# Sample attention over a paged latent cache: four pages in four column groups of TensorE, with its buffers laid in the room of the weight splits

## What was changed

The scores of four pages go to four 32-row strips of one PSUM bank, so that page j of a round is computed in columns 32j to 32j+31 of TensorE; the 16 heads are padded to 32 with zeros. The products of probabilities and pages are laid out in the same way, and a last matmul with the matrix `sel` adds the four strips. The softmax works on 128 partitions instead of 16; its maximum and its sum are combined over the four strips. Two pages' rotary keys are transposed at once. ScalarE copies the even transposed pages, VectorE the odd ones, into a buffer for all eight pages, which lies in the room of `hi`; a third page buffer lies in the room of `lo`. So the chunks C_UV to C_UV+3 are split after the sample attention instead of during the key up-projection. The pages of the first sample are requested ahead of the value chunks, those of the second when the latent queries are done.

```diff
@@ buffers
+        qlat = sb("qlat", [P, LT, NB, 32], F32, mid_at)
+        qrz = sb("qrz", [P, 2, NB, 32], F32, mid_at + 6144)
+        cpage_h = sb("cpage_h", [P, 2, PAGES, LORA], F32, h_at)
+        cpage_l = sb("cpage_l", [P, PAGES, LORA], F32, lo_at)
+        ctp = sb("ctp", [P, PAGES, LT, P], F32, hi_at)
+        krp = sb("krp", [P, 2, 2, P], F32, mla_at + 6144)
...
@@ page transfers
+            def pages(b):
+                if b >= 3:
+                    sp.wait_ge(s.s_out, b - 2)
+                for g in range(PAGES):
...
+            pages(0)
+            for u in range(8):
+                chunk(C_UV + u, rows4(I["w_uv"].rearrange("c h d -> c (h d)"), 0, 256 * u))
+            sp.wait_ge(s.ql_done, H)
+            pages(1)
+            sp.wait_ge(s.chunk_used, C_UV)
+            for b in range(2, NB):
+                pages(b)
@@ ScalarE (act)
             for u in range(8):
-                split(C_UK + 4 + u)
+                if u < 4:
+                    split(C_UK + 4 + u)
...
+            for b in range(NB):
+                page_copy(b, 0)
+                if b:
+                    sample_exp(b - 1)
+                page_copy(b, 2)
+                key_copy(b, 0)
+                page_copy(b, 4)
+                page_copy(b, 6)
+                key_copy(b, 1)
+                if b:
+                    sample_turned(b - 1)
+            sample_exp(NB - 1)
+            act.wait_ge(s.s_scored, NB)
+            split(C_UV)
+            sample_turned(NB - 1)
+            split(C_UV + 1)
@@ VectorE (dve)
+            def sample_max(b):
...
+                dve.wait_ge(s.s_scored, b + 1)
+                step(dve.tensor_tensor(own_s[:, :], mis[0][0:32, 2 * P:2 * P + NB],
+                                       kc[0:32, K_OWN + NB * b:K_OWN + NB * b + NB], ALU.add))
+                step(dve.tensor_reduce(pmax[:, :], mis[0][:, 0:2 * P], AX.X, ALU.max))
+                after(1)
+                step(dve.tensor_reduce(gmax[:, 4:5], own_s[:, :], AX.X, ALU.max))
+                after(2)
+                for j in range(4):
+                    step(dve.tensor_copy(gmax[:, j:j + 1], pmax[32 * j:32 * j + 32, :]))
+                after(7)
+                step(dve.tensor_reduce(gmax[:, 5:6], gmax[:, 0:5], AX.X, ALU.max))
+                after(8)
+                for j in range(4):
+                    step(dve.tensor_scalar(nmax[32 * j:32 * j + 32, :], gmax[:, 5:6], -ATTN_SCALE, None, ALU.mult))
...
+            for b in range(NB):
+                if b:
+                    sample_max(b - 1)
+                if b >= 2:
+                    latent_out(b - 2)
+                for g in range(1, PAGES, 2):
+                    page_copy(b, g)
+                if b:
+                    sample_inverse(b - 1)
+                    sample_scale(b - 1)
@@ TensorE (pe)
+            def turn_round(b, r):
+                for j in range(4):
+                    g = 4 * r + j
+                    n = PAGES * b + g
+                    pe.wait_ge(s.page_in[b % 3][g], 32 * (b // 3 + 1))
+                    if n >= 3:
+                        copied(pe, n - 3)
                     for k in range(LT):
...
+                        last = pe.transpose(acc[n % 3][:, P * k:P * k + P], page_rows(b, g)[:, P * k:P * k + P], ident)
+                    last.then_inc(s.pg_turned, 1)
...
+            def score_round(b, r):
+                copied(pe, PAGES * b + 4 * r + 2)
+                copied(pe, PAGES * b + 4 * r + 3)
+                pe.wait_ge(s.kr_copied, 2 * b + r + 1)
+                for k in range(LT):
+                    for j in range(4):
+                        pe.matmul(mis[0][32 * j:32 * j + 32, P * r:P * r + P], qlat[:, k, b, :],
+                                  ctp[:, 4 * r + j, k, :], start=k == 0, stop=False)
+                for j in range(4):
+                    pe.matmul(mis[0][32 * j:32 * j + 32, P * r:P * r + P], qrz[:, j % 2, b, :],
+                              krp[:, r, j // 2, :], start=False, stop=True)
...
+            def attend(b):
+                pe.wait_ge(s.s_pT, 2 * b + 2)
+                pe.wait_ge(s.s_inv, 2 * b + 1)
+                for r in range(2):
+                    for j in range(4):
+                        pe.matmul(mis[3][32 * j:32 * j + 32, :], probT[:, r, 32 * j:32 * j + 32],
+                                  page_rows(b, 4 * r + j), start=r == 0, stop=r == 1 and j > 0)
+                pe.matmul(mis[3][0:32, :], probT_own[:, :], cnew[:, :], start=False, stop=True).then_inc(s.s_out, 1)
...
+            for b in range(NB):
+                turn_round(b, 0)
+                turn_round(b, 1)
+                if b:
+                    turn_probs(b - 1)
+                score_round(b, 0)
+                if b:
+                    attend(b - 1)
+                score_round(b, 1)
+                score_own(b)
+                if b:
+                    combine(b - 1)
...
-            value_pair(0)
-            sample_step(0, NB, False, True)
-            pe.wait_ge(s.ol_ready, NB)
...
+            turn_probs(NB - 1)
+            value_pair(0)
+            attend(NB - 1)
             scores(0)
+            combine(NB - 1)
```

More of the change, by code:

```diff
@@ L158, in build @@
         raw = sb("raw", [P, RAW, 4, 256], F32)
+        hi_at = at[0]
         hi = sb("hi", [P, SPLIT, 4, 256], F32R)
+        lo_at = at[0]
         lo = sb("lo", [P, SPLIT, 4, 256], F32R)
@@ new lines, in build @@
+        ptab = sb("ptab", [1, NB * PAGES], I32, mid_at + 8192)
+        olh = sb("olh", [P, LT, H, NB], F32R, mid_at)
+        oll = sb("oll", [P, LT, H, NB], F32R, mid_at + 2048)
+        olat = sb("olat", [P, LT, H, NB], F32, rg_at)
+        small_at = rg_at + 2048
+        stats = sb("stats", [P, 16], F32, small_at)
+        own_s = sb("own_s", [32, NB], F32, small_at + 64)
+        gmax = sb("gmax", [32, 8], F32, small_at + 96)
+        pmax = sb("pmax", [P, 1], F32, small_at + 128)
+        nmax = sb("nmax", [P, 1], F32, small_at + 160)
@@ new lines, in build @@
+        psum2 = sb("psum2", [P, 2], F32, small_at + 192)
+        rsum = sb("rsum", [P, 2], F32, small_at + 224)
+        sel = sb("sel", [P, 32], F32, small_at + 256)
+        same = sb("same", [P, 4, 32], F32, small_at + 384)
+        kn = sb("kn", [P, H, S], F32, f_at)
+        cpage_h = sb("cpage_h", [P, 2, PAGES, LORA], F32, h_at)
+        cpage_l = sb("cpage_l", [P, PAGES, LORA], F32, lo_at)
+        ctp = sb("ctp", [P, PAGES, LT, P], F32, hi_at)
+        kpage = sb("kpage", [P, 3, PAGES, ROPE], F32, mla_at)
@@ L255, in build @@
+        krp = sb("krp", [P, 2, 2, P], F32, mla_at + 6144)
+        prob_s = sb("prob_s", [P, 2 * P + NB], F32, pt_at)
+        probT = sb("probT", [P, 2, P], F32, pt_at + 1056)
+        probT_own = sb("probT_own", [NB, 32], F32, pt_at + 2080)
+        sout = sb("sout", [P, LORA], F32, pt_at + 2208)
+        assert (2208 + 2048) // 4 <= PT_FF + FF_ROWS * FT
         Vs = sb("Vs", [P, 2, 2, 256], F32, mla_at)
@@ L333, in build @@
         s.pg_turned = sem("pg_turned")
-        s.pg_c = sem("pg_c")
-        s.pg_k = sem("pg_k")
-        s.qb_ready = sem("qb_ready")
+        s.q_zero = sem("q_zero")
+        s.pg_even = sem("pg_even")
+        s.pg_odd = sem("pg_odd")
+        s.kr_turned = sem("kr_turned")
+        s.kr_copied = sem("kr_copied")
+        s.sel_step = sem("sel_step")
         s.s_scored = sem("s_scored")
@@ L339, in build @@
         s.s_exp = sem("s_exp")
+        s.s_sum = sem("s_sum")
+        s.s_inv = sem("s_inv")
         s.s_norm = sem("s_norm")
@@ L361, in build @@
         s.gw_loaded = [sem(f"gw_loaded{n}") for n in range(2)]
-        s.page_in = [[sem(f"page_in{n}_{g}") for g in range(4)] for n in range(4)]
+        s.page_in = [[sem(f"page_in{n}_{g}") for g in range(PAGES)] for n in range(3)]
         s.mid_sent = [sem(f"mid_sent{n}") for n in range(4)]
@@ L459, in build, with page_rows, copied @@
                 r += m
+        def page_rows(b, g):
+            n = b % 3
+            return cpage_l[:, g, :] if n == 2 else cpage_h[:, n, g, :]
+        def copied(engine, n):
+            engine.wait_ge((s.pg_even, s.pg_odd)[n % 2], n // 2 + 1)
         @block.sync
@@ L534, in _ @@
                 chunk(C_UK + u, rows4(I["w_uk"].rearrange("c h d -> c (h d)"), 0, 256 * u))
-            for u in range(8):
-                chunk(C_UV + u, rows4(I["w_uv"].rearrange("c h d -> c (h d)"), 0, 256 * u))
+            kcache = I["cache_k_rope"]
+            ccache = I["cache_kv_latent"]
+            def pages(b):
+                if b >= 3:
+                    sp.wait_ge(s.s_out, b - 2)
+                for g in range(PAGES):
+                    page = sp.value_load(ptab[0:1, PAGES * b + g:PAGES * b + g + 1], min_val=0, max_val=PHYS - 1)
+                    sp.dma_start(page_rows(b, g), ccache[ds(page, 1), :, :].rearrange("a k c -> k (a c)"))\
+                        .then_inc(s.page_in[b % 3][g], 16)
+                    sp.dma_start(kpage[:, b % 3, g, :], kcache[ds(page, 1), :, :].rearrange("a k c -> k (a c)"))\
```

(212 more changed lines are left out.)

29 lines of the change are left out of this document (3 added, 26 removed).

## The computation

```python
# 16 heads, latent 512, rotary 64, 8 pages of 128 keys for each of 8 samples, all f32
c_past = cache_kv_latent[page_table].reshape(dbsz, -1, KV_LORA)
kr_past = cache_k_rope[page_table].reshape(dbsz, -1, ROPE_DIM)

def sample_attention(q_lat, q_rope, c_new, kr_new, c_past, kr_past):
    t = q_lat.shape[1]                     # 1
    past = c_past.shape[1]                 # 1024
    s_past = (jnp.einsum('bqhc,bkc->bhqk', q_lat, c_past)
              + jnp.einsum('bqhr,bkr->bhqk', q_rope, kr_past)) * ATTN_SCALE
    s_new = (jnp.einsum('bqhc,bkc->bhqk', q_lat, c_new)
             + jnp.einsum('bqhr,bkr->bhqk', q_rope, kr_new)) * ATTN_SCALE
    ...
    p = jax.nn.softmax(jnp.concatenate([s_past, s_new], axis=-1), axis=-1)
    return (jnp.einsum('bhqk,bkc->bqhc', p[..., :past], c_past)
            + jnp.einsum('bhqk,bkc->bqhc', p[..., past:], c_new))
```

## Where the time went without the edit

| | us |
|---|---|
| median of 3 runs | 2783.23 |
| lowest, highest | 2783.04, 2788.47 |
| span of the profiled execution | 2787.2 |
| TensorE busy | 2630.7 (94%) |
| VectorE busy | 1648.2 (59%) |
| ScalarE busy | 1121.7 (40%) |

### Its profile

The page is one execution under the profiler, slowest core; times in us unless marked ns, Lnnn a source line. Parts: engine busy times, 40 slices in busy tenths (PEclk is TensorE's granted clock), DMA queues, the critical chain, the costliest instruction groups (busy, mean ns, idle before and its releaser), DMA issues.

```text
span 2787.2 us, 54670 instructions
## 1 busy us (share of the span) xinstructions
PE 2630.7 (94%) x20425; PEld 2488.0 (89%) x20425; DVE 1648.2 (59%) x2583; ACT 1121.7 (40%) x1531; POOL 252.7 (9%) x337
## 2 busy tenths in 40 slices
PE   5988979999999999997889999996999999999998
PEld 5988979999999999997886556896999999999997
DVE  5889567654666466648642214448665566556655
ACT  4366344443443344435423222334443344334433
POOL 1043130000000000022300000022000000000012
PEclk9999989999999999998989999998999999999999
DMA  6534535555555555553413330152555555555552
GB/s 202 182 126 147 187 121 159 181 183 180 180 180 182 180 177 180 181 168 108 120 55 110 94 106 17 64 179 96 185 180 180 179 179 180 183 176 179 180 185 75
DMA packets 435802, 425.46 MB, mean 153 GB/s; under 512 B 37308, under 2 KB 424468, under 8 KB 435432
## 3 DMA queue, kind: packets, MB, share of 16 engines
q1 hardware_dynamic: 432088, 415.63, 47.8%
q0 software_dynamic: 3200, 6.06, 0.7%
q10 hardware_dynamic: 432, 2.66, 0.3%
HBM read 420.86 MB, written 3.95 MB: 152 GB/s over the span
## 4 chain that ended last, share of the span: by engine, by line
PE 85%; DVE 8%; issue 3%; POOL 2%; ACT 1%; SPq 0%; DMA 0%; DVEq 0%; POOLq 0%; ACTq 0%
PE acc L1513 24%; PE acc L1514 24%; PE acc L1515 24%; PE mis L1750 2%; PE mis L1772 2%; DVE lo L1002 2%; DVE f L1224 2%; DVE ssum L1014 1%; PE acc L1740 1%; PE mis L1751 1%; ACT hi L693 1%; PE mis L1821 1%; DVE xnl L1031 1%; PE mis L1820 1%; POOL aa L614 0%
## 5 line engine op out<-in xcount | busy, mean ns | idle before, releaser
L1002 DVE TENSOR_TENSOR lo<-raw,hi 128x1024 fp32r<-128x1024 f32 x752 | 908.4, 1224 | 830.0 <-ACT hi L693 829.1
L693 ACT ACTIVATE hi<-raw 128x1024 fp32r<-128x1024 f32 x752 | 786.2, 1055 | 930.8 <-PE acc L1515 928.7
L1513 PE MATMUL acc<-xnh,hi 128*128 128x264 f32 x3664 | 1057.3, 289 | 65.7 <-issue 29.8
L1515 PE MATMUL acc<-xnh,lo 128*128 128x264 f32 x3664 | 1053.3, 287 | 0.0
L1514 PE MATMUL acc<-xnl,hi 128*128 128x264 f32 x3664 | 1051.7, 287 | 0.0
L1513 PEld LDWEIGHTS acc<-xnh,hi 128*128 128x128 f32 x3664 | 703.9, 192 | 71.6 <-issue 47.0
L1514 PEld LDWEIGHTS acc<-xnl,hi 128*128 128x128 f32 x3664 | 703.8, 192 | 0.4
L1515 PEld LDWEIGHTS acc<-xnh,lo 128*128 128x128 f32 x3664 | 699.3, 191 | 0.0
L1513 PE MATMUL acc<-hh,hi 128*128 128x264 f32 x2112 | 602.3, 285 | 0.0
L1515 PE MATMUL acc<-hh,lo 128*128 128x264 f32 x2112 | 602.2, 285 | 0.0
L1514 PE MATMUL acc<-hl,hi 128*128 128x264 f32 x2112 | 601.1, 285 | 0.0
(11 more groups left out here) (292 smaller groups left out, 2242.6 us busy)
## 6 DMA issues: line engine op xcount, KB each, us to landing
raw<-in_w_ffn_g SPq DMA_DIRECT2D x192, 512.0 KB, 4.5
raw<-in_w_ffn_u SPq DMA_DIRECT2D x192, 512.0 KB, 4.3
raw<-in_w_ffn_d SPq DMA_DIRECT2D x192, 512.0 KB, 3.7
raw<-in_w_rg_in SPq DMA_DIRECT2D x64, 512.0 KB, 5.1
raw<-in_w_rg_o SPq DMA_DIRECT2D x32, 512.0 KB, 4.6
cpage<-in_cache_kv_latent SPq DMA_DIRECT2D x64, 256.0 KB, 2.5
raw<-in_w_mla_o SPq DMA_DIRECT2D x32, 512.0 KB, 3.4
raw<-in_w_dkv SPq DMA_DIRECT2D x8, 512.0 KB, 4.6
```

The costliest lines, as they stand in the source:

```text
L693: act.activation(hi[:, c % SPLIT, :, 0:n], raw[:, c % RAW, :, 0:n], ACT.Copy).then_inc(s.hi_ready, 1)
L1002: dve.tensor_tensor(lo[:, c % SPLIT, :, 0:n], raw[:, c % RAW, :, 0:n], hi[:, c % SPLIT, :, 0:n].bitcast(F32), ALU.subtract).then_inc(s.lo_ ...
L1513: pe.matmul(out, wh, xh, start=start, stop=False)
L1515: return pe.matmul(out, wl, xh, start=False, stop=stop)
```

## Expected

TensorE was taken to set the pace in sample attention: 113 us from column groups less 20 us for transfers, softmax chain and later splits gives 93 us off 2783.23 us, predicted 2690 us, range 2665 to 2765.

## On the chip

New time over old: 0.964, so faster.

The median after is 2686.01 us (2685.32 to 2686.58, 3 runs) against 2783.23 us before; the ratio is 0.964, with a 95% interval of 0.9622 to 0.9657.

A forecast was written before the change was run, and what follows sets the result against it.

The forecast's parts named there:

- The term of 113 us: Sample attention on TensorE: with four column groups side by side, 150.9 us of scores and products shrink to about 38 us.
- The limit on the step: Sample attention: 14.4 us a sample remain on TensorE; page transfers, eight pages issued in 13.7 us, a second limit close behind.
- The 20 us taken off: Deducted from 113 us: page transfers, softmax chain ahead of VectorE's page copies (one to two us a sample), later value-weight splits.
- The early request of the first sample's pages: Page transfers: loading them earlier gives little, because the second sample's pages begin only once the latent queries are done.
- The way to the other side: Sample attention: column groups run one after another, 150.9 us stay, chain and splits add some 10 us, 2793 us; one in five.
- The clock: TensorE: idle-ridden, at a lower granted clock, it would eat part of the gain; no size or chance given.

## Looking back

### Why the forecast was right, and where its reasons were not

**The main cause is that TensorE works in four column groups at the same time.** Shown: with the same instructions, transfers and copies, but all scores and products of seven samples in one column group (whose sample output is then not the reference's), the kernel took 2751.2 us instead of 2686.0, 65 us more. Set against the kernel before as measured beside each of them, the one-group kernel gains 36.4 us and the kernel after 97.2, which makes it 61. So some 61 to 65 of the 97 us gained come from the column groups. Sixteen product instructions (512 columns each) take 1.83 us in four groups and 6.96 us in one, a factor of 3.8; a round of forty score instructions takes 1.11 and 4.39 us, a factor of 4.0. The Trainium skill, TensorEngine Tiling (Array Packing), Theoretical Speedup, gives up to 4x where a small dimension, here that of the stationary columns, is at most 32; the trace agrees.

**The term of 113 us.** The forecast let 150.9 us of scores and products shrink to about 38 us; they shrank to 41.4 us. The size was right, but not all of it is due to the groups. In one group the same work takes 53.7 + 15.3 + 37.5 + 14.1 = 120.6 us, with only the first sample in four groups, so some 30 of the 109.5 us have other causes. Scoring four pages in one round and with keys padded to 128 rows takes 1.10 us a page (4.39 / 4), where before a page took 1.30 us.

**The other third.** Between the profiled runs of before and of the kernel with one group lie 41.1 us (36.4 between the medians). The first sample's result reaches its last transposition on TensorE at 1515.64 us before and at 1493.94 us there: 21.7 us. Of these, 9.0 us are an earlier start of the transposes, 1465.7 instead of 1474.8 us. The kernel after, whose program is the same up to there, starts at 1469.9 us, so about 4 of the 9.0 us differ from one execution to the next. The rest of the earlier start goes with the value weights that are no longer split during the key up-projection: from 1370 us on, TensorE waits 5.8 us there for VectorE's low parts of the key weights, against 8.7 us before; this was not tested by itself. The remaining 12.7 us lie in the passes of the first two samples and were not divided further. Six steps take 157.5 us before and 137.8 us there, 3.3 us a sample: 1.6 us from the scores, 1.1 us from transposing two pages' keys at once, and about half a microsecond from a wait for the copied query that is gone.

**The limit on the step.** The forecast had 14.4 us a sample, with the page transfers (13.7 us for eight) a second limit close behind. The step is 13.8 us, and the transfers are not behind but in front: TensorE's own work is 11.3 us. The forecast's 14.4 us spread the stage's start and end over the samples, 28.5 us each; a step in the trace before took 26.2 us (157.5 / 6), and less the forecast's own 14.1 us (113 / 8) that is 12.1 us, already under the queue's 13.7. Shown in both directions: one more transfer for each page cost 30.5 us, and moving the keys' transfers to an idle queue gave 15.0 us and left TensorE without a pause.

**The 20 us taken off.** The forecast put them on the softmax chain ahead of VectorE's copies, one to two us a sample, on the transfers, and on the later splits. This is the step whose reason failed: with the transfers out of the way TensorE was busy for 67.75 of 67.75 us in six samples, so the chain costs it nothing there. The loss is the transfer queue's, 15.0 us in all. Only behind the last sample, with no next sample to fill the time, does TensorE wait: 2.03 us for the softmax, 1.48 us for the later split and 2.29 us for VectorE's low part of the result, 5.8 us against 2.7 before.

**The early request of the first sample's pages.** The forecast said that it gives little. With these pages requested late the kernel took 2690.8 us, 4.8 us more, with runs from 2687.9 to 2699.2; its queue came 4.7 us later to the second sample.

**The way to the other side.** The forecast feared, at one chance in five, that the four groups would run one after another. They do not. When the matmuls were ordered group by group, the kernel still took only 2699.5 us, since by the trace the next group's matmuls begin before the earlier group's have ended.

**The clock.** The forecast named a lower granted clock as a risk. In six of the steps it averages 0.96, and in two of them a stretch of work that takes 4.74 us at 1.00 took 6.3 us at 0.73, together 3.1 us more of TensorE's time. As the transfer queue sets the step, how much of that lengthened the kernel is not shown.

**Where luck came in.** The sum of the forecast, 113 less 20 us, came within 4 us of the measured 97, but not term by term. About 80 us are the groups' (2751.2 us in one group against 2671.1 in four with the transfers relieved); the queue takes back 15; and the other third, with the cheaper transposes of the keys and the earlier start, was not in the forecast as such. That these added up to its figure is partly luck.

### What to carry to other kernels

Where a matmul has at most 32 stationary columns and several independent ones are at hand, placing their outputs in the four 32-row strips of a PSUM bank ran them about four times as fast here, for f32 data with 128 to 512 moving columns. Before such a change, divide the new busy time by the number of steps and set it beside the issue time of the transfers that feed a step: here the queue, at 1.6 us for a page's two transfers, became the limit at once, and giving half of the issues to an idle queue was worth another 15 us. To undo a suspected overlap, take away the resource (one group for all), not only the order: a changed order left part of the overlap in place.

### What the runs showed of the hardware beyond that

By the trace's start times, matmuls of a later group can begin before matmuls of another group that precede them in the program: with the groups in turn, products began at 1536.23 us and the last scores before them at 1536.45 us.

In two of the six steps of the kernel after, the granted clock fell. (1.00 is the upper of TensorE's two levels, 2.4 GHz; a mean below 1 has stretches at the lower, 1.2 GHz.) The same piece of work in three steps, from the last transposed keys to the start of the second score round (columns as in the windows above):

```profile
1499.18:1503.92 4.74, 4.74 (x67) 2.26 (x65) 0.92 (x3) 0.83 (x3) 0.00 (x0) 1.00 0.55 164
1513.88:1520.17 6.29, 6.29 (x67) 3.44 (x65) 0.93 (x3) 0.83 (x3) 0.00 (x0) 0.73 0.63 185
1554.65:1560.95 6.30, 6.30 (x68) 3.30 (x66) 0.92 (x3) 0.83 (x3) 0.00 (x0) 0.73 0.57 170
```

```profile
1513.38 0.66 PE L1808 MATMUL acc<-kc,cpage_h 128*128 128x128 f32 x4 [1.89 <-DMA kpage<-in_cache_k_rope]
...
1515.20 1.93 PE L1825 MATMUL mis<-ctp,qlat 128*32 128x128 f32 x32
...
1554.15 0.66 PE L1808 MATMUL acc<-kc,cpage_h 128*128 128x128 f32 x4 [0.92 <-DMA kpage<-in_cache_k_rope]
...
1568.38 0.66 PE L1808 MATMUL acc<-kc,cpage_h 128*128 128x128 f32 x4 [1.20 <-DMA kpage<-in_cache_k_rope]
```

Before the first fall the engine had waited 1.89 us; its next score round took 1.93 us, the one after it, at 1520.17, 1.08 us. Before the second it had waited 0.86 and 0.92 us. After a wait of 1.20 us, at 1568.38 us, the next score round took 1.08 us, so the length of the last wait alone does not tell whether the clock falls. With the transfers relieved, the granted clock is 1.00 throughout the six samples.
